# Mixer of a hybrid encoder: pooling products regrouped two and two, transposes one and three, and another chunk order in the first output tile

**Trace summary.** The page is one execution under the profiler, slowest core; times in us unless marked ns, Lnnn a source line. Parts: engine busy times, 40 slices in busy tenths (PEclk is TensorE's granted clock), DMA queues, the critical chain, the costliest instruction groups (busy, mean ns, idle before and its releaser), DMA issues.

```text
span 2696.4 us, 37511 instructions; the slowest of 8 cores (2669.3 to 2696.4 us)
## 1 busy us (share of the span) xinstructions
PE 2461.2 (91%) x13064; PEld 1119.1 (42%) x13064; DVE 1203.7 (45%) x2207; ACT 998.5 (37%) x1457; POOL 236.4 (9%) x206
## 2 busy tenths in 40 slices
PE   3676679689999999999999999999999999999997
PEld 1242234234444444444444444444444444444343
DVE  2661163344434644364444544364434644363334
ACT  4531223232532444242532444252523344223443
POOL 0000000010301003000301002000301011000030
PEclk8888889889999999999999999999999999999999
DMA  8989979667365435644365445544465436433452
GB/s 257 306 218 203 202 160 183 156 165 211 128 194 201 141 140 175 203 175 158 134 194 198 149 145 166 206 170 158 144 198 186 152 130 191 172 110 103 146 165 106
DMA packets 103029, 465.23 MB, mean 173 GB/s; under 512 B 11584, under 2 KB 11968, under 8 KB 70848
## 3 DMA queue, kind: packets, MB, share of 16 engines
q1 hardware_dynamic: 73296, 385.10, 43.5%
q0 software_dynamic: 8096, 24.77, 7.0%
q10 hardware_dynamic: 21456, 52.96, 5.9%
HBM read 451.39 MB, written 58.72 MB: 189 GB/s over the span
## 4 chain that ended last, share of the span: by engine, by line
PE 80%; DMA 10%; DVE 4%; ACT 3%; issue 2%; SPq 0%; ACTq 0%; DVEq 0%
PE psum L429 40%; PE psum L442 21%; PE psum L410 12%; DMA sb_e_bf<-wpack 5%; DMA sb_wslots<-wscratch 2%; PE psum L550 2%; DMA sb_hT<-wpack 2%; PE psum L398 2%; ACT sb_wslots L999 1%; PE psum L458 1%; PE psum L460 1%; DVE sb_R L1363 1%; ACT L893 0%; DVE sb_hT L1372 0%; DVE sb_yT L1372 0%
## 5 line engine op out<-in xcount | busy, mean ns | idle before, releaser
L429 PE MATMUL psum<-sb_hnF,sb_wslots 128*128 128x512 bf16 x5632 | 1288.8, 385 | 49.2 <-DVE sb_hid L1363 27.4
L429 PEld LDWEIGHTS psum<-sb_hnF,sb_wslots 128*128 128x128 bf16 x5632 | 550.9, 99 | 724.9 <-issue 94.4
L442 PE MATMUL psum<-sb_hid,sb_wslots 128*128 128x512 bf16 x2816 | 620.7, 382 | 25.0 <-ACT sb_wslots L999 20.3
L1363 DVE TENSOR_TENSOR sb_hid<-sb_silu_t,psum 128x512 bf16<-128x512 f32 x352 | 242.0, 687 | 830.3 <-PE psum L429 665.1
L442 PEld LDWEIGHTS psum<-sb_hid,sb_wslots 128*128 128x128 bf16 x2816 | 276.6, 98 | 363.9 <-issue 37.8
L906 ACT ACTIVATE sb_silu_t<-psum 128x512 f32<-128x512 f32 x352 | 209.8, 596 | 396.4 <-PE psum L429 385.2
L884 ACT ACTIVATE sb_sqF<-sb_hT 128x512 bf16<-128x512 f32 x200 | 122.2, 626 | 544.2 <-DVE sb_hT L1409 539.1
L1409 DVE SCALAR_TENSOR_TENSOR sb_hT<-psum,sb_hT 128x512 f32<-128x512 f32 x128 | 88.5, 691 | 415.7 <-PE psum L442 415.7
L410 PE MATMUL psum<-sb_hnM,sb_wslots 128*128 128x512 bf16 x744 | 170.4, 383 | 21.9 <-ACT sb_wslots L999 21.5
L2025 POOL TENSOR_TENSOR sb_R<-sb_R,sb_rstdE 128x512 f32<-128x512 f32 x56 | 80.9, 1445 | 1128.3 <-DVE sb_R L1599 1128.3
L410 PE MATMUL psum<-sb_yT,sb_wslots 128*128 128x512 bf16 x512 | 115.7, 379 | 9.0 <-DVE sb_yT L1372 8.0
(11 more groups left out here) (135 smaller groups left out, 1740.4 us busy)
## 6 DMA issues: line engine op xcount, KB each, us to landing
sb_wslots<-wscratch SPq DMA_DIRECT2D x211, 1024.0 KB, 5.2
sb_wslots<-wscratch SPq DMA_DIRECT2D x120, 704.0 KB, 5.1
sb_yT<-x SPq DMA_DIRECT2D x112, 256.0 KB, 6.3
sb_hT<-wpack SPq DMA_DIRECT2D x17, 1024.0 KB, 16.0
sb_hT<-x ACTq DMA_DIRECT2D x64, 256.0 KB, 5.0
out<-sb_hT ACTq DMA_DIRECT2D x64, 256.0 KB, 3.8
wscratch<-wpack POOLq DMA_DIRECT2D x15, 1024.0 KB, 22.7
wscratch<-sb_wslots ACTq DMA_DIRECT2D x13, 1024.0 KB, 11.5
```

Source lines behind the costliest of these rows:

```text
L429: ins = pe.matmul(up_bank(m, second), lhsT=slot_of(blk)[:, o:o + 128], rhs=hnF[:, k, :], start=k == 0, stop=k == 7)
L442: ins = pe.matmul(dn_bank(dt_), lhsT=slot_of(blk)[:, k * 128:(k + 1) * 128], rhs=hid[:, k, :], start=k == 0, stop=k == NM - 1)
L1363: return dve.tensor_tensor(out=o, in0=a, in1=b, op=op)
```

**Starting point.**

- median of 3 runs: 2700.87 us (2692.79 to 2896.85)
- profiled execution: 2697.95 us, span of its slowest core 2696.4 us
- spans of the eight cores: 2669.3 to 2696.4 us, granted TensorE clock 0.962 to 0.968
- TensorE matmul busy: 2461.2 us (91%)
- VectorE, ScalarE, GpSimd busy: 1203.7 (45%), 998.5 (37%), 236.4 us (9%)
- chain that ended last: PE 80%, DMA 10%, DVE 4%, ACT 3%

**Task.**

```python
h = x
h = h + 0.5 * swiglu(rmsnorm(h, ffn1_norm), w1, w3, w2)          # D_FF = 2816
z = rmsnorm(h, mix_norm) @ w_in
y_ssm  = s5_mixer(z[..., :512], ...)      # scan, gelu, then y * sigmoid(y @ w_glu + b_glu)
y_pool = pool_mixer(z[..., 512:], ...)    # 4 groups: (window mean - value) @ w_pool[g] * pool_scale
y = concat([rmsnorm(y_ssm, ssm_out_norm), rmsnorm(y_pool, pool_out_norm)], -1)
h = h + y @ w_out
h = h + 0.5 * swiglu(rmsnorm(h, ffn2_norm), ...)
gate = sigmoid(rmsnorm(h, ple_gate_norm) @ w_ple_gate)
h = h + gate * rmsnorm(p @ w_ple_proj, ple_norm)
out = rmsnorm(h, final_norm)
```

**Modification.** In `back` (windows 1 to 6) the four pooling products, before three in one slot and one in the next, stand two and two. The four transposes, before two in one slot and two in the next, stand one and three; VectorE's copies of them (`turned`) follow. In all eight windows the first output tile (m = 0) no longer waits for all eight chunks of `yT` ahead of its first matmul: it begins with the chunks 4 to 7 of the pooling, and waits for each chunk on its own.

```diff
@@ mix_out (TensorE) @@
-                if m == 0:
-                    pe.wait_ge(yn, 8 * w + 8)
-                begin(("O", w, m))
-                product(("O", w, m), lambda k: slot_of(blk)[:, ((m % 4) * 8 + k) * 128:((m % 4) * 8 + k + 1) * 128], yT, 8)
+                key = ("O", w, m)
+                begin(key)
+
+                for k in (4, 5, 6, 7, 0, 1, 2, 3):
+                    if m == 0:
+                        pe.wait_ge(yn, 8 * w + (k - 3 if k >= 4 else k + 5))
+                    o = ((m % 4) * 8 + k) * 128
+                    ins = pe.matmul(bank(key), lhsT=slot_of(blk)[:, o:o + 128], rhs=yT[:, k, :], start=k == 4, stop=k == 3)
+                ins.then_inc(m_full, 1)
@@ back (TensorE) @@
-                for gi in range(3):
-                    pool_out(w, gi)
-                yield
-
+                pool_out(w, 0)
+                pool_out(w, 1)
+                yield
+
+                pool_out(w, 2)
                 pool_out(w, 3)
                 turn(w, 0)
+                yield
+
                 turn(w, 1)
-                yield
-
                 turn(w, 2)
                 turn(w, 3)
                 sum_pool_out(w)
@@ back (VectorE) @@
                 turned(w, 0)
+                gate_norm(v, 6, 7)
+                yield
                 turned(w, 1)
-                gate_norm(v, 6, 7)
-                yield
                 turned(w, 2)
                 turned(w, 3)
                 yield
```

**Forecast.** TensorE was taken to bound the kernel where the change acts, so only its stops can be given back: -7.8 - 8.0, about -16, taken as 14, so 2700.9 - 14 = 2687 us; range 2676 to 2699 us.

**Effect.** Run time went down by 0.95%.

The changed kernel took 2676.17 us in the median of 7 runs against 2708.69 us for the kernel before in the same comparison. The ratio is 0.9905, with a 95% interval of 0.9878 to 0.9932, so it is 0.95% faster. The profiled execution has a span of 2675.7 us on its slowest core. On both sides, and in the experiments, some runs were disturbed and took 4 to 16% longer; the ratios leave them out, while the two medians above count all seven runs.

A forecast was written before the change was run, and what follows sets the result against it.

The forecast's parts named there:

- The size of the stops: TensorE's two stops in six windows, taken at their idle time of 1.30 and 1.34 us: 7.8 and 8.0 us.
- The deduction for later waits: Of the summed gain of about 16 us, 14 was taken, since some may turn up as waits further on.
- The first output tile: With pooling chunks first, its 1.34 us wait for the last state chunk goes: 8.0 us in six waits.
- The third pooling product: One slot later, its 1.30 us wait for the last state output's bank goes: 7.8 us in six windows.
- The way to end slower: Gate products wait for three copies behind the hidden-layer product: 2.9 us in six windows, 18 us, ending at about 2703 us.

**Why the prediction was right, and what it sized too small.**

**Main cause, shown.** The kernel is faster because TensorE no longer stops at two places in each of the six windows that `back` serves. Before, the third pooling product idled 1.30 us for the bank of the last state output, and the first output tile 1.34 us for the last normalised state chunk; after, neither wait is in the trace of these windows. The round from one window to the next fell from 300.63 to 297.66 us, and in the five middle rounds TensorE's time without work fell from 15.6 to 2.4 us. With the regrouped slots alone it was about 299.2 us, with the output tile alone 299.13 us: two separate stops, each worth some 1.5 us, which add up. Six windows at 2.97 us make 17.8 us.

**Why these waits stood in the way.** The prediction said that TensorE bounds the kernel there, so that only its stops can be given back. That held: in the five middle rounds it was busy 1487.8 of 1503.4 us before, 1486.0 of 1488.4 us after. Its matmuls kept to the program's order: behind each of the two waits the FFN matmuls stood still too. The Trainium skill says the same in "PSUM — Partial Sum Buffer", section "Engine vs sequencer instructions": matmuls start and complete in program order. The traces agree: the third product started at 989.73 us after 1.30 us of standing still, and the sixteen FFN matmuls that the program has behind it began only then, in the kernel before:

```profile
989.97 3.61 PE L429 MATMUL psum<-sb_hnF,sb_wslots 128*128 128x512 bf16 x16
```

**The size of the stops: too small by a tenth.** The prediction took a stop at the idle time of its row, 1.30 and 1.34 us. The runs show 1.47 and 1.50 us. A row of sixteen matmuls shows 3.62 us of busy time, but the next one starts 3.45 us after its start: the row holds some 0.17 us of tail that the next work overlaps when nothing waits. At a stop nothing overlaps it, so the stop costs its idle time and the tail: 1.34 + 0.17 = 1.51 us, and 1.30 + 0.17 = 1.47 us. The starts say the same. These are the 32 FFN matmuls ahead of the first output tile, in the kernel before and after:

```profile
1048.02 7.07 PE L429 MATMUL psum<-sb_hnF,sb_wslots 128*128 128x512 bf16 x32
```

```profile
1043.42 7.07 PE L429 MATMUL psum<-sb_hnF,sb_wslots 128*128 128x512 bf16 x32
```

Before, the tile started at 1056.43, 8.41 us behind their start; after, at 1050.33, 6.91 us behind it, 1.50 us sooner. The sum was thus 17.8 us and not 15.8.

**The deduction for later waits: wrong.** The prediction took 2 us off, since some of the gain might turn up as waits further on. Nothing did: the two shares add to the whole, and TensorE's idle time in the middle rounds fell by 13.2 us in five rounds, 2.64 us a round, exactly the two waits.

**The first output tile: right.** It was forecast that the four pooling chunks cover the time until the last state chunk is written. After, the tile starts 1.24 us before that and wants the chunk 7 x 0.216 = 1.51 us after its start, so it does not wait; 0.27 us are to spare where the forecast had some 0.5. Both halves of the edit were needed: with a wait for each chunk but the state chunks first, the round was 298.41 us, 0.74 us worse.

**The third pooling product: right, but not the whole of it.** The prediction counted its move one slot later and took the regrouped transposes only as a risk. With the products moved but the transposes left two and two, the second of them waited 0.92 us for ScalarE's two reads of the third product's bank, and the round was 298.77 us, 1.10 us worse. One transpose and then three keeps the second transpose a slot away from that bank; this was a part of the gain and not its price.

**The way to end slower: its price was misread.** It was feared that the gate products would wait for three copies at 0.75 us each behind a product of 0.69 us, 2.9 us in all. The row of 0.75 us held two copies; three take 1.08 us after. And the first gate product needs only the first of them, with two transposes and the sum in between. It came without a wait.

**The time: inside the range by little, and partly by luck.** The forecast was 2687 us, and 2676.17 us were measured, 0.2 us above the lower edge of the range. Of the 10.8 us between, 3.8 are the two steps above (17.8 us and not 14). For the other 7 us the prediction has no step: it counted from 2700.9 us, the median of three runs of the kernel before, and such medians scatter by several microseconds, as the next paragraph shows. That the time still fell inside the range is partly luck.

**What stays open.** The measured ratio means some 18 to 33 us of about 2705, with 25.7 us in its middle, some 8 us more than the two stops explain. In the two profiled executions there is no such surplus. Over the eight cores the mean span fell from 2682.8 to 2663.6 us, 19.1 us: 15.1 us in the five middle rounds, 3.0 us behind them, where the sixth `back` stands, and 1.1 us in the opening up to the first state output of window 1, where the change acts only in one output tile. This opening scatters from core to core, from 641 to 668 us before and from 638 to 666 us after, while the rounds do not; in both executions the slowest core is one with a long opening (665.7 and 665.5 us). In the comparison the kernel before ranged from 2692.79 to 2720.08 us without its one run of 2896.85 us, the changed one from 2671.60 to 2677.21 us without its one run of 2918.56 us. Taken beside the experiments, the kernel before had a median of 2691.7 us in eight runs, without five of 2800 us and more. That is 16.6 us above the 2675.1 us of those six runs of the changed kernel, though the two were not taken side by side. So the surplus is likely scatter of the earlier runs of the kernel before, and that was not shown.

**What to carry to other kernels.**

Where one engine runs at its limit and side work shares banks in turn, go through its waits one by one: each names the product that comes too early. Here moving it one slot later, together with what takes its bank next, gave the whole stop back. A product that sums over chunks can begin with the chunks that are ready first and wait for the rest singly; here each of the two gave half of the stop. A round of a steady loop, read from two starts of one instruction, tells effects of a few tenths of a microsecond apart that whole runs can't.

**What the runs showed of the hardware.**

Waits between the matmuls of one sum, already met, cost nothing that shows: with eight of them in the first output tile, the sixteen matmuls of two tiles took 3.62 us as a row and 3.45 us from start to next start, as those without. A stop that the profile shows as 1.34 us of idle time cost 1.50 us.
